# A two-block transformer on one core: index scores, picks and picked-token attention moved among the projections, output projection split in two parts

## The diff under test

Tiles of the mixer's input projection are taken in another order: index tiles and the latent first. The index scores are made between the projections' tiles, all 18 pick rounds run on VectorE right behind them, and the 12 attention units are spread over the later projections and VectorE's preparation of the recurrence (`pe_pick`, `act_pick`, `vec_unit`). The picks' mask is now added with one matmul a unit as before (`cat["eights"]`). The output projection uses all eight banks and all four weight slots: a first part over inner tiles 3 to 7, with the sums of the head norm among it, and a second part over tiles 0 to 2. The multiplications themselves stay as they were.

```diff
-AHEAD = [*range(10), TQ, TQ + 1, TK, TK + 1, TG, SIK]
-BEHIND = [SQ + 2, SC, SQ, SQ + 1, *range(SIQ, SIQ + 4)]
+ORDER = [*range(SIQ, SIQ + 4), SIK, SC, *range(10), SQ, SQ + 1, SQ + 2, TQ, TQ + 1, TK, TK + 1, TG]
...
+        scores2, d0 = room(i0, DEEP, T)
+        pn_two, d0 = room(d0, 2, T)
+        pn2 = [pn_two[:, 0, :], pn_two[:, 1, :], hT[:, 7, T:TC]]
+        st2, d0 = room(d0, DEEP, 8)
+        pT2, _ = room(r0, 2, 2 * T)
+        pT2 = pT2.rearrange("p g (c q) -> p g c q", c=2)
+        olat = [y2[:, 0, :], y2[:, 1, :], y2[:, 2, :], yr[:, 0, :], yr[:, 1, :], yr[:, 2, :]]
...
+        UNITS = 12
+        PICK_STEPS = UNITS + LAG + 1
+
+        def pe_pick(pe, l, i):
+
+            if i < UNITS:
+                h, qt = divmod(i, 2)
+                j = pe.take("V")
+                plan[f"score{l}", i] = j
+                pe.wait_ge(freed["V"][j % 4], pe.opens(j))
+                bank = banks["V"][j % 4]
+                pe.eng.matmul(bank[:, 0:T], qlat[:, h, P * qt:P * qt + P], fs[:, SC, :], start=True, stop=False)
+                pe.eng.matmul(bank[:, 0:T], cat["eights"], acc[:, qt, :], start=False, stop=True).then_inc(full["V"][j % 4], 1)
+            u = i - LAG
+            if 0 <= u < UNITS:
+                j = pe.take("A")
+                plan[f"turned{l}", u] = j
+                pe.wait_ge(freed["A"][j % 4], pe.opens(j))
+                pe.wait_ge(pick_normed, pe.next(pick_normed))
+                for c in range(2):
+                    ins = pe.eng.transpose(banks["A"][j % 4][:, c * P:(c + 1) * P], pn2[u % DEEP][:, c * P:(c + 1) * P], cat["ident"])
+                ins.then_inc(full["A"][j % 4], 1)
+            u -= 1
+            if u >= 0 and u % 2:
+                j = plan[f"turned{l}", u]
+                pe.wait_ge(freed["A"][j % 4], pe.frees(j))
+                j = pe.take("A")
+                pe.wait_ge(freed["A"][j % 4], pe.opens(j))
+                for c in range(2):
+                    ins = pe.eng.matmul(banks["A"][j % 4][:, 0:T], ctok[:, c, :], pT2[:, u // 2 % 2, c, :], start=c == 0, stop=c == 1)
+                ins.then_inc(full["A"][j % 4], 1)
+
+        def act_pick(act, l, i):
+
+            if i < UNITS:
+                j = plan[f"score{l}", i]
+                b = i % DEEP
+                act.wait_ge(pick_max, act.next(pick_max))
+                act.eng.activation(scores2[:, b, :], banks["V"][j % 4][:, 0:T], ACT.Exp, bias=st2[:, b, 0:1], scale=0.125,
+                                   accum_out=st2[:, b, 2:3]).then_inc(freed["V"][j % 4], 1)
+                act.wait_ge(freed["V"][j % 4], act.frees(j))
+                act.eng.sem_inc(pick_summed, 1)
+            u = i - LAG
+            if 0 <= u < UNITS:
+                j = act.take("A")
+                act.wait_ge(full["A"][j % 4], act.fills(j))
+                act.eng.activation(pT2[:, u // 2 % 2, :, u % 2 * P:u % 2 * P + P],
+                                   banks["A"][j % 4][:, 0:T].rearrange("p (c q) -> p c q", c=2),
+                                   ACT.Copy).then_inc(freed["A"][j % 4], 1)
+            u -= 1
+            if u >= 0 and u % 2:
+                act_out(act, olat[u // 2], width=T)
+
+        def vec_unit(v, l, i):
+
+            if i < UNITS:
+                j = plan[f"score{l}", i]
+                nm = st2[:, i % DEEP, 0:1]
+                v.wait_ge(full["V"][j % 4], v.fills(j))
+                v.eng.tensor_reduce(nm, banks["V"][j % 4][:, 0:T], AX.X, ALU.max, negate=True).then_inc(v_self, 1)
+                v.wait_ge(v_self, v.next(v_self))
+                v.eng.tensor_scalar(nm, nm, 0.125, None, ALU.mult).then_inc(v_self, 1)
+                v.wait_ge(v_self, v.next(v_self))
+                v.eng.sem_inc(pick_max, 1)
+            u = i - DEEP + 1
+            if 0 <= u < UNITS:
+                b = u % DEEP
+                v.wait_ge(pick_summed, v.next(pick_summed))
+                v.eng.reciprocal(st2[:, b, 5:6], st2[:, b, 2:3]).then_inc(v_self, 1)
+                v.wait_ge(v_self, v.next(v_self))
+                if u >= DEEP:
+                    j = plan[f"turned{l}", u - DEEP]
+                    v.wait_ge(full["A"][j % 4], v.fills(j))
+                v.eng.tensor_scalar(pn2[b], scores2[:, b, :], st2[:, b, 5:6], None, ALU.mult).then_inc(v_self, 1)
+                v.wait_ge(v_self, v.next(v_self))
+                v.eng.sem_inc(pick_normed, 1)
...
+            plan[f"index{l}"], plan[f"read{l}"] = [], []
+            w = by_k(stream.next(pe))
+            pe_tiles(pe, w, KD, [(0, P, T), (P, 24, T)], lambda k, n: hT[:, k, 0:n], True)
+            for tt in range(2):
+                rows(w, P + 16, 8, tt)
+            tiles(3)
+            j = pe.job["A"] - 1
+            w = by_k(stream.next(pe))
+            tile(w, 0)
+            pe.wait_ge(freed["A"][j % 4], pe.frees(j))
+            index(0, 4)
+            j = pe.take("V")
+            plan[f"latent{l}"] = j
+            pe.wait_ge(freed["V"][j % 4], pe.opens(j))
+            pe.wait_ge(a_pe, pe.next(a_pe))
+            pe.eng.matmul(banks["V"][j % 4][:, 0:T], ones[128], sqr[:, 2, :], start=True, stop=True).then_inc(full["V"][j % 4], 1)
+            tile(w, 1)
+            index(4, 4)
+            w = by_k(stream.next(pe))
+            tile(w, 0)
+            index(8, 4)
+            tile(w, 1)
+            index(12, 4)
+            tiles(3)
+            plan[f"lerp{l}"] = pe.job["A"] - 1
+            tiles(2)
+            j = pe.take("A")
+            pe.wait_ge(freed["A"][j % 4], pe.opens(j))
+            pe.wait_ge(v_pe, pe.next(v_pe))
+            for tt in range(2):
+                ins = pe.eng.transpose(banks["A"][j % 4][:, P * tt:P * tt + P], fs[:, SC, P * tt:P * tt + P], cat["ident"])
+            ins.then_inc(full["A"][j % 4], 1)
+            plan[f"kk{l}"] = pe.job["V"]
...
+            uk, uv = par(f"uk_{l}", 0, 384), par(f"uv_{l}", 0, 384)
+            for h in range(6):
+                j = pe.take("A")
+                pe.wait_ge(freed["A"][j % 4], pe.opens(j))
+                pe.eng.matmul(banks["A"][j % 4][:, 0:T], uk[half(h), P * (h // 2):P * (h // 2) + P], fs[half(h), SQ + h // 2, :],
+                              start=True, stop=True).then_inc(full["A"][j % 4], 1)
+            w = by_k(stream.next(pe))
+            tile(w, 0)
+            pe.wait_ge(freed["A"][j % 4], pe.frees(j))
+            pe_pick(pe, l, 0)
+            tile(w, 1)
+            pe_pick(pe, l, 1)
+            w = by_k(stream.next(pe))
+            tile(w, 0)
+            turned_in = pe.job["A"] - 1
+            pe_pick(pe, l, 2)
+            tile(w, 1)
+            pe_pick(pe, l, 3)
+            plan[f"rots{l}"] = pe.job["V"]
...
+            pe_pick(pe, l, 4)
+            w = by_k(stream.next(pe))
+            rows(w, 0, CH, 0)
+            pe_pick(pe, l, 5)
+            plan[f"ret{l}"] = pe.job["V"]
             pe.wait_ge(v_pe, pe.next(v_pe))
             for h in range(4):
                 j = pe.take("V")
...
                 q, k = fs[half(h), TQ + h // 2, :], fs[half(h), TK + h // 2, :]
                 pe.eng.matmul(bank[:, 0:T], k[:, 0:P], q, start=True, stop=True)
                 pe.eng.matmul(bank[:, T:T + P], k[:, P:T], q[:, P:T], start=True, stop=True).then_inc(full["V"][j % 4], 1)
-            rows(by_k(stream.next(pe)), 0, CH)
+            pe_pick(pe, l, 6)
+            rows(w, 0, CH, 1)
             values = pe.job["A"] - 1
+            pe_pick(pe, l, 7)
+            pe_pick(pe, l, 8)
...
+            for i in (9, 10, 11):
+                pe_pick(pe, l, i)
             plan[f"norms{l}"] = pe.job["V"]
...
+            for i in range(12, PICK_STEPS):
+                pe_pick(pe, l, i)
+            j = pe.job["A"] - 1
+            pe.wait_ge(freed["A"][j % 4], pe.frees(j))
+            for t in range(3):
+                j = pe.take("A")
+                pe.wait_ge(freed["A"][j % 4], pe.opens(j))
+                for h in (2 * t, 2 * t + 1):
+                    ins = pe.eng.matmul(banks["A"][j % 4][half(h), 0:T], uv[:, 64 * h:64 * h + 64], olat[h], start=True, stop=True)
+                ins.then_inc(full["A"][j % 4], 1)
...
+            means = [pe.take("V") for _ in range(3)]
+            squared = [pe.take("V") for _ in range(3)]
+            plan[f"means{l}"], plan[f"variance{l}"] = means[0], squared[0]
+
+            pe.stage()
+
+            def sums(jobs, src):
+                for t, j in enumerate(jobs):
+                    pe.wait_ge(freed["V"][j % 4], pe.opens(j))
+                    pe.eng.matmul(banks["V"][j % 4][:, 0:T], ones[64], src[:, t, :], start=True, stop=True).then_inc(full["V"][j % 4], 1)
+
+            def out(c, ks):
+                p, j = outs[c]
+                for k in ks:
+                    ins = stream.mm(pe, banks[p][j % 4][:, 0:T], weights[c // 2][:, k, (c % 2) * P:(c % 2 + 1) * P], y2[:, k, :],
+                                    k == 3, k == 2)
+                if ks[-1] == 2:
+                    ins.then_inc(full[p][j % 4], 1)
+
```

(191 more changed lines are left out.)

172 lines of the change are left out of this document (54 added, 118 removed).

## The program it belongs to

```python
h = rmsnorm(x, mix_norm[l])                       # x: 256 tokens x 1024
p_a, p_b, p_c = split(h @ w_in[l])                # 1280, 1096, 1024 columns (+ 16 in layer 1)
r, k, v, w_lo, a_lo, g_lo = split(shift_lerp(p_a, mu))
o_a = rwkv7_mixer(...)                            # 6 heads of 64, a recurrence over 256 tokens
#   y = _rwkv7_recurrence(r, decay, k, v, -kk, kk * a)
#   y = head_layernorm(y) * ln_w + ln_b ; y = y + sum(r * k * r_k) * v ; y = y * g
o_b = dsa_mixer(...)
#   c = rmsnorm(c_kv); q_lat = (q @ w_uk) / 8
#   score = sum_h iw_h * relu(iq_h @ ik)          # 8 index heads, causal
#   idx = top_k(score, 64)                        # picks
#   o_lat = softmax(q_lat @ c[idx]) @ c[idx]      # 6 heads
#   o_b = o_lat @ w_uv
o_c = retention_mixer(...)                        # 4 heads, rotated q and k, norm, silu gate
x = x + concat([o_a, o_b, o_c]) @ w_out[l]
x = x + 0.5 * swiglu_2(rmsnorm(x, ffn2_norm[l]), ...)
```

## The kernel as it stood

| | |
|---|---|
| median of 3 runs | 3409.1 us |
| profiled execution, its own time | 3408.24 us |
| its span in the profile | 3406.4 us |
| TensorE matmul busy | 3224.1 us (95%) |
| VectorE busy | 1687.3 us (50%) |
| ScalarE busy | 1194.0 us (35%) |
| TensorE, 2400 to 2500 us | 80.93 us busy, granted clock 0.86 |
| TensorE, 3100 to 3200 us | 81.04 us busy, granted clock 0.85 |
| TensorE, 2600 to 2700 us | 100.00 us busy, granted clock 1.00 |

### Its profile

The page is one execution under the profiler, slowest core; times in us unless marked ns, Lnnn a source line. Parts: engine busy times, 40 slices in busy tenths (PEclk is TensorE's granted clock), DMA queues, the critical chain, the costliest instruction groups (busy, mean ns, idle before and its releaser), DMA issues.

```text
span 3406.4 us, 50180 instructions
## 1 busy us (share of the span) xinstructions
PE 3224.1 (95%) x20684; PEld 2692.3 (79%) x20684; DVE 1687.3 (50%) x2364; ACT 1194.0 (35%) x1803; POOL 62.6 (2%) x27
## 2 busy tenths in 40 slices
PE   6999989998999989999999999999889999997998
PEld 4777856653888878887666999998779999886898
DVE  2223348674332343333355556653756656358465
ACT  4222243462322242223235434432244443232443
POOL 0000012000000000000000000000100000001000
PEclk8999989999999999999999999999899999998999
DMA  6544312472222222222211554543124545330353
GB/s 279 199 153 168 137 61 74 154 292 74 90 96 99 99 74 99 99 94 88 94 70 38 191 182 163 184 148 124 39 87 181 183 166 178 127 119 2 136 186 112
DMA packets 60727, 437.99 MB, mean 129 GB/s; under 512 B 6752, under 2 KB 8032, under 8 KB 8160
## 3 DMA queue, kind: packets, MB, share of 16 engines
q1 hardware_dynamic: 59216, 424.70, 34.2%
q0 software_dynamic: 576, 7.26, 0.5%
q10 hardware_dynamic: 720, 2.91, 0.2%
HBM read 433.78 MB, written 1.05 MB: 128 GB/s over the span
## 4 chain that ended last, share of the span: by engine, by line
PE 84%; DVE 8%; ACT 4%; DMA 2%; issue 1%; DVEq 0%; SPq 0%; ACTq 0%
PE bankA L546 29%; PE bankV L546 28%; PE bankA L479 13%; PE bankV L479 4%; PE bankA L385 2%; DMA ring<-in_stream 2%; DVE arena L933 1%; PE bankA L1072 1%; PE bankV L1035 1%; ACT arena L333 1%; PE bankV L1779 1%; PE bankA L1061 1%; ACT w_hi L410 1%; ACT h_hi L340 1%; DVE arena L937 1%
## 5 line engine op out<-in xcount | busy, mean ns | idle before, releaser
L416 DVE TENSOR_TENSOR w_lo<-ring,w_hi 128x2048 fp32r<-128x2048 f32 x264 | 605.1, 2292 | 866.5 <-ACT w_hi L410 865.6
L410 ACT ACTIVATE w_hi<-ring 128x2048 fp32r<-128x2048 f32 x264 | 504.1, 1909 | 649.5 <-PE bankA L546 528.9
L546 PE MATMUL bankA<-h_hi,w_lo 128*128 128x256 f32 (+2 forms) x1408 | 463.4, 329 | 45.7 <-DVE h_lo L458 30.8
L546 PE MATMUL bankV<-h_hi,w_lo 128*128 128x256 f32 (+2 forms) x1408 | 456.5, 324 | 4.9 <-DVE w_lo L416 4.9
L546 PE MATMUL bankA<-h_lo,w_hi 128*128 128x256 f32 (+2 forms) x1408 | 459.2, 326 | 0.0
L546 PE MATMUL bankA<-h_hi,w_hi 128*128 128x256 f32 (+2 forms) x1408 | 458.9, 326 | 0.0
L546 PE MATMUL bankV<-h_hi,w_hi 128*128 128x256 f32 (+2 forms) x1408 | 454.3, 323 | 0.0
L546 PE MATMUL bankV<-h_lo,w_hi 128*128 128x256 f32 (+2 forms) x1408 | 454.3, 323 | 0.0
L546 PEld LDWEIGHTS bankA<-h_hi,w_lo 128*128 128x128 f32 (+1 forms) x1408 | 270.2, 192 | 78.4 <-issue 37.2
L479 PE MATMUL bankA<-hT,ring 128*128 128x256 f32 (+2 forms) x1168 | 304.1, 421 | 13.2 <-ACT hT L333 6.7
L479 PEld LDWEIGHTS bankA<-hT,ring 128*128 128x128 f32 (+1 forms) x1168 | 223.8, 193 | 89.8 <-issue 55.4
(11 more groups left out here) (288 smaller groups left out, 4343.2 us busy)
## 6 DMA issues: line engine op xcount, KB each, us to landing
ring<-in_stream SPq DMA_DIRECT2D x404, 1024.0 KB, 4.8
shared<-in_tab POOLq DMA_DIRECT2D x1, 2144.0 KB, 11.2
xT<-in_xT ACTq DMA_DIRECT2D x1, 2048.0 KB, 16.8
arena<-in_bias POOLq DMA_DIRECT2D x1, 2048.0 KB, 8.7
pk<-in_pack POOLq DMA_DIRECT2D x1, 1613.0 KB, 11.1
shared<-in_tab POOLq DMA_DIRECT2D x1, 1280.0 KB, 14.3
out<-hT SPq DMA_DIRECT2D x1, 1024.0 KB, 4.5
const<-in_const ACTq DMA_DIRECT2D x1, 513.0 KB, 5.4
```

The costliest lines, as they stand in the source:

```text
L410: act.eng.activation(w_hi[:, sp % 2, :], ring[:, c % WEIGHT_SLOTS, :], ACT.Copy).then_inc(hi_made, 1)
L416: v.eng.tensor_tensor(w_lo[:, sp % 2, :], ring[:, c % WEIGHT_SLOTS, :], w_hi[:, sp % 2, :].bitcast(F32), ALU.subtract).then_inc(used[c % W ...
L546: ins = pe.eng.matmul(out, l[wc], r, start=start and q == 0, stop=stop and q == 2)
```

## Measured

Run time stayed within half a per cent, up by 0.46%.

The changed kernel took 3424.86 us (median of 5 runs, 3422.92 to 3425.28) against 3409.1 us before: ratio 1.0046, 95% interval 1.0033 to 1.0058. It is slower by 15.8 us, where 18 us less were forecast.

A forecast was written before the change was run, and what follows sets the result against it. TensorE was taken to bound both mixers. Per mixer, savings of 11 us on attention, 2 in the scan and 2 in the output norm, less 4 and 2 us of new waits, net 9; 18 for both gives 3391 us, range 3375 to 3406.

The forecast's parts named there:

- What leaves the tail: Behind the scan: 32.4 us of attention per mixer leave, 7.4 of them VectorE waits, plus about 2 us of output-norm wait.
- What the same matmuls cost among the projections: Attention matmuls in their new place: estimated 21 us per mixer at the higher clock without waits, saving 11 us.
- Picks out of the scan: In the scan, whose steps wait partly on picks (1.85 us before one state update): about 2 us saved per mixer.
- New waits between key sums and scan: VectorE has nearly as much to do as TensorE there, some 55 to 60 us each: 4 us lost per mixer.
- What the moved projections had covered: Between key sums and scan: index projections no longer lie there; mentioned as the reason for new waits, without its own size.
- The next layer's start: Next feed-forward layer: output projection holds all four weight slots, so first weights land late and need splitting: 2 us lost.
- The clock: Attention behind the scan: some matmuls ran at the lower clock; the 21 us estimate for them assumed the higher clock.
- The opposite case: VectorE sets projections-to-scan time; TensorE waits 12 us there, 5 us at the feed-forward layer: 3413 us; slower given 0.11.

## Looking back

### Why the prediction was wrong

The step that failed is the overlap of TensorE and VectorE between the key sums (matmuls for the norm of the recurrence's keys, behind its projections) and the scan (the recurrence itself). The prediction had TensorE wait there 4 us more per mixer, as it had added up the work of the two engines but not laid it out in the order of their queues. TensorE waits 11 to 12 us more. That is the main cause of the 15.8 us, together with 4.6 us instead of 2 at the start of each following layer and 2.4 us at the block inverses, which the forecast didn't have. Two of these waits come from what stands ahead in a queue. TensorE now waits 5.16 us in each mixer for 0.5 us of VectorE's work (the weights of one attention unit) that stands behind the retention's norm in VectorE's queue, and 4.6 us at each following layer, since all four weight slots were held and the next weights came late. With both of these mended, and everything else of the change kept, the kernel took 3406.43 us against 3405.36 us of the kernel before in the same runs (ratio 1.0003, interval 0.9993 to 1.0012), where the change itself had 1.0046. So these two waits are the difference between the loss and a draw. What keeps the 18 us away that had been forecast is what is left: with both mended TensorE still waits 8.6 us between key sums and scan in the second mixer, and 2.4 us at the block inverses.

Step by step, us per mixer:

- **What leaves the tail.** It was said that 32.4 us of attention go, and 2 us of waiting in the head norm. Right: from the head norm's sums to the next layer the time fell from 66.4 to 35.1 us. That is 31.3 us, or 35.9 without the 4.6 us of new waiting there, of which 1.5 are matmuls behind the attention that moved too. Of the 7.4 us of waits that the prediction puts down to VectorE, the last 0.5 were for ScalarE.
- **What the same matmuls cost among the projections.** Said 21 us. By their spacing at the higher clock they took about 18: 12 score pairs at 0.86 us, 12 transpositions at 0.22, 6 outputs at 0.87. The estimate was 3 us too high, but the matmuls behind the wait of 5.16 us ran at the lower clock and gave 2.3 of them back.
- **Picks out of the scan.** Said 2 us. The scan's waits by the timeline fell from 8.9 to 7.7 us (the one before the first update of the state from 1.85 to 0.71), so 1.2 us. 0.8 us too high.
- **New waits between key sums and scan.** Said 4 us. This is the step that failed. They rose from 0.5 to 11.6 us in the second mixer, and to 12.3 in the first. The work of the two engines had been added up and found nearly equal, 55 to 60 us each, and equal sums were read as an overlap with little waiting. But each unit of attention crosses from TensorE to VectorE to ScalarE and back several times, and a crossing can wait for what the other queue does first. For the largest wait this is shown: with the last attention units put ahead of the retention's norm in VectorE's queue, and ahead of the silu in ScalarE's, the 5.16 us were gone, 1.77 us came back at the scan's products, and the kernel took 3415.56 us (ratio 1.0029). For the smaller ones it isn't.
- **What the moved projections had covered.** Named in the prediction, but without a term of its own. With the index scores and picks moved and the attention left behind the scan, the kernel was slower than the one before by a ratio of 1.0071 (1.0047 to 1.0096), with 9.5 us of waits in this stretch. So the cover was worth having. In the full change the attention stands in its place; how much of the 11.6 us is the lost cover and how much the attention's own crossings isn't parted by any run.
- **The next layer's start.** Said 2 us. The wait was 4.6 us. The path was the one described (slot held, weights late, the split of their low part `w_lo` late), but the additions to x had not been seen to stand behind `w_lo` in VectorE's queue. With the last two of the eight column tiles taken out of the two-part order, so that three slots were held, the wait was 0.2 us.
- **The first level of the block inverses.** Not seen. TensorE now waits 2.4 us for VectorE's mask product. Before, the latent query matmuls and a transposition ran in this place (2.18 and 0.44 us on the timeline), and there was no wait; the change put them ahead of the scan. No run put them back.
- **The clock.** It was expected to cost less, as the tail had run partly at the lower level. It fell behind the longest new waits instead. The granted clock by stretches of 5 us around the 5.16 us wait in the changed kernel (us, busy TensorE, weight loads, VectorE, ScalarE, GpSimd, clock, DMA share, GB/s):

```profile
3100.00:3105.00 5.00, 3.85 (x18) 2.69 (x17) 1.89 (x8) 4.18 (x10) 0.00 (x0) 1.00 0.01 2
3105.00:3110.00 5.00, 0.71 (x4) 0.37 (x3) 4.86 (x5) 2.29 (x4) 0.00 (x0) 0.85 0.00 0
3110.00:3115.00 5.00, 3.65 (x10) 2.73 (x11) 2.39 (x8) 1.15 (x3) 0.00 (x0) 0.50 0.00 0
```

  After the wait TensorE stands at the lower of its two levels (1.2 GHz, granted 0.50), and a pair of transpositions lasts 0.66 us instead of 0.38. The Trainium skill (TensorE: Matmul & The Clock Gate, What's actually happening) describes such a gate on an array that has been idle; this trace agrees, with 0.71 us of busy TensorE in the 5 us ahead.

The measured terms of the second mixer, in us: saved are 32.4 - 18 = 14.4 on the attention, 2 in the head norm and 1.2 in the scan, 17.6 in all. New waits are 11.1 + 4.6 + 2.4 = 18.1. The lower clock behind the wait of 5.16 us costs an estimated 2.3: the matmuls from 3110.87 to 3116.29 us took 4.5 us without their waits, where their spacing at the higher clock gives 2.2. That makes 18.1 + 2.3 - 17.6 = 2.8 us slower, and 5.5 were measured: the sum doesn't close, and the other 2.7 us are spread over small differences that weren't taken apart. The lower clock behind the key sums is no new cost, as it was there in both kernels: granted 0.54 from 3010 to 3015 us before and 0.50 from 3050 to 3055 us after. Before, it fell on the matmuls that rotate the retention's q and k (3.6 us, now 2.0), and after on 16 matmuls of a projection (6.10 us instead of 3.62). In the first mixer, 11.2 us slower, the waits are 12.3, 4.7 and 2.4 us; the rest wasn't taken apart.

The opposite case that was written down, that VectorE sets the time between projections and scan, with 12 us of waits there and 5 us at the layer, had nearly the right waits. Its mechanism is right in part: the largest wait went with the order of the queues, but VectorE does come late to the scan (1.77 us) once that is mended. It was still priced at 3413 us, as its sum had neither the 2.4 us wait nor the lower clock, and it was given as the less likely one.

### What to carry to other kernels

Work that is moved to fill an engine's idle time also leaves a place, and what ran there may have covered another engine's preparation: list for each moved piece who was working behind it. Equal sums of work on two engines don't overlap by themselves; when pieces cross between in-order queues, look at what stands directly ahead of each crossing in the other queue, and put long operations that nobody waits for yet (here reciprocals of 1.75 us) behind short ones that somebody does (here 0.5 us of attention weights). An output projection in two parts should keep only as many weight slots as cover the wait, since the next layer's first weights need one too.

### What the runs showed that was not expected

- The two waits were worth more in time together than apart. Mended alone they moved the ratio by 0.0008 (the held slot) and 0.0017 (the order in the queues), together by 0.0043. In the profiles the two mixers' sum fell from 515.5 us in the changed kernel to 507.7, 505.1 and 494.1, which adds up better (7.8 and 10.4, together 21.4). But the part ahead of the first mixer, which no edit touches, was longer than in the changed kernel's profile by 8.0, 4.6 and 5.1 us, and in the profiled executions that hid a part of each gain. What makes it vary is open: it ended between 2289.7 and 2297.7 us in the six profiles. So stretches were compared within a profile, from the mixer's own start.
- The lower clock at the start of the feed-forward layer cost nothing that shows at the layers' end. Behind the first mixer's wait of 4.7 us the granted clock was 0.50 from 2546 to 2551 us, and TensorE came to the layer's next wait, 2.3 us for a weight split, 19.5 us into the layer, instead of 18.2 with three slots held and no such wait ahead. Yet the layers between the two mixers took 404.2 us in the changed kernel, 404.5 with three slots, and 405.3 before. Where the 1.3 us were made up wasn't looked for.
